# Expert weights in eight neighbouring rows to a partition, with the activations turned by columns eight apart

## The chip, the cores and the metric

One Trainium2 chip, of which the kernel uses one core. The metric is the device time of one execution in microseconds; comparisons go by the median of several executions.

## The reference

One encoder layer on x of 2048 tokens by 1024 columns, all in float32. After a mixer (latent attention beside a gated short convolution, one output projection, a gated residual), comes the part that matters here:

```
h2 = modulate(rms_norm(x, norm2_g), sh2, sc2)
g_logits = h2 @ w_rg + b_rg            # 4 groups
e_logits = h2 @ w_re + b_re            # 32 experts, 8 to a group
# best group, then the two best experts in it, with their gates
for each expert e, for the tokens that chose it:
    a = silu(xb @ w_gate[e]) * (xb @ w_up[e])     # 1024 -> 256
    y += gate * (a @ w_down[e])                   # 256 -> 1024
x = x + g2 * y ;  out = rms_norm(x, final_g)
```

sh2 and sc2 are pieces 3 and 4 of the modulation, a product of silu(c) with w_ada, plus b_ada. Each product above sums over all 1024 columns, so the order in which a sum takes its columns is free as long as both factors use the same one.

## The kernel before, in words

Six stages follow one another on the core: project, attend, mix, route, experts, combine. In all of them 1024 columns are taken as KD = 8 slices of P = 128, with slice k holding columns 128k to 128k + 127; a matrix of 1024 rows is loaded with "(k p) n -> p k n", so that partition p holds rows p, 128 + p, and so on, each of them one contiguous run in memory.

**mix** (L1236) goes through 16 tiles of 128 tokens, the middle twelve in a hardware loop. For each tile TensorE makes the output projection in two halves (L1347, 24 matmuls of 512 columns a half), the sums of squares (L1355), the turns of the tile before (`turn_x`, L1358: eight 128 x 128 transposes of the normalised tile xs, L1362, into a PSUM bank), and the router's product of the tile before that (`route`, L1366, L1370: 8 products, each shown as two matmul records of 36 columns, with the turned tile as the stationary operand). ACT copies the turned tile out (L1543). In tile 0 TensorE also sums the columns of the modulation (`modulation_columns`, L1408: 16 products with one column, 32 records, each with a block of `macc` as the stationary operand), and DVE adds the bias to them and scales the router's weights by them (`router_scale`, L1493), reading bias and norm gain from `cols`, a tile that the first stage made. In tile 1 the router's shift is made (L1418) and DVE adds it to the router's bias (L1490). ACT's DMA queue loads the router's weights and biases at the start (L1522 to L1527), ahead of ACT's first copy (L1533). The order on each engine is the program's; semaphores join them. xs is also stored to memory (xs_dram).

**route** finds groups, experts, gates and each token's rank in its expert.

**experts** (L1722) has a hardware loop over rounds (one round here) and in it one over 15 pairs of experts, with the first and last pair's halves outside it. A round takes up to 192 tokens of each expert, as 128 + 64. At its start five tables are summed by matmuls (L1920) and give the token numbers. Then:

- SP (L1772) loads gate, up and down weights of each expert, 1 MB each, with two buffers each. wg and wu wait for `up_done` of the expert that held the buffer (L1781), wd for DVE's split of the old wd (L1784).
- POOL gathers rows of xs_dram by indirect DMA: xa[0] and xb for the even expert of a pair and the 64 others (L1805, L1806, at L1792), xa[1] for the odd one (L1813), two pairs ahead of the scatter (L1796), which adds results to x2_dram.
- TensorE turns the gathered rows (`turn_even`, L1853: 16 transposes in four groups, L1863 and L1864; `turn_odd`, L1867: 8, L1874). DVE and ACT copy them out of PSUM with the modulation's scale and shift of slice k (L1946, L2080, from `modc`). `gate_up` (L1877, L1886) has 32 products per expert, shown as 64 matmul records of 192 columns, with the weights as the stationary operand; `down` (L1894) has 24 matmuls of 512 columns.
- TensorE's order in the loop (L1926): gate and up of the odd expert, two groups of turns, a half of down, two groups of turns, the rest of down, gate and up of the next even expert, the odd turns, both parts of down.

In a transpose the rows that are turned are the stationary operand, which LDWEIGHTS (engine PEld in the profile) loads; the identity moves. **combine** normalises and stores the output.

Of the kernel before, what the change touches and what calls it, by code (L numbers as in the profile page):

```python
# [8 lines left out]
P = 128  # L9
# [4 lines left out]
ALU = mybir.AluOpType  # L14
# [3 lines left out]
D = 1024  # L18
# [1217 lines left out]
def mix(nc, T, st):  # L1236


    with ExitStack() as ctx:
# [16 lines left out]
        x2, xs, xT = sb("x2", [P, 2, D]), sb("xs", [P, 2, D]), sb("xT", [P, 2, KD, P])  # L1256
        mstat, xstat = sb("mstat", [P, 2, 2, 2]), sb("xstat", [P, 2, 3])
        bank = ctx.enter_context(nc.psum_tensor("mbank", [P, 8, 512], F32))
        sums, logit_bank, turn = bank[:, 0, 0:2], bank[:, 1, 0:NR], bank[:, 2:4]
# [77 lines left out]
        def _(pe):  # L1337
# [20 lines left out]
            def turn_x(t, b):  # L1358
                pe.wait_ge(xs_ready, t + 1)
                pe.wait_ge(x_copied, t)  # L1360
                for k in range(KD):
                    ins = pe.transpose(turn[:, k // 4, (k % 4) * P:(k % 4 + 1) * P], xs[:, b, k * P:(k + 1) * P],  # L1362
                                       ident)
                ins.then_inc(x_turned, 1)
# [43 lines left out]
            def modulation_columns():  # L1408
                pe.wait_ge(ld_macc[1], 16)
                for k in range(2 * KD):  # L1410
                    ins = pe.matmul(turn[:, 0, k:k + 1], macc[:, 2 + k // 4, k % 4 * P:(k % 4 + 1) * P],
                                    cst[:, C_ONE:C_ONE + 1], start=True, stop=True)
                ins.then_inc(mod_summed, 1)
# [13 lines left out]
        def _(ve):  # L1427
# [65 lines left out]
            def router_scale():  # L1493
                ve.wait_ge(mod_summed, 2)
                ve.tensor_tensor(modc[:, 16:32], turn[:, 0, 0:16], cols[:, 24:40], ALU.add).then_inc(mod_read, 1)
                ve.wait_ge(mod_read, 2)
                ve.scalar_tensor_tensor(modc[:, 24:32], modc[:, 24:32], 1.0, cols[:, R_N2:R_N2 + 8], ALU.add, ALU.mult
                                        ).then_inc(mod_read, 1)
                ve.wait_ge(mod_read, 3)
                ve.wait_ge(ld_r, 16 * 4)  # L1500
                for k in range(KD):
                    ve.tensor_scalar(wrs[:, k], wr[:, k], modc[:, 24 + k:25 + k], None, ALU.mult)
                    ins = ve.tensor_scalar(shift[:, k], cst[:, C_ONE:C_ONE + P], modc[:, 16 + k:17 + k], None, ALU.mult)
                ins.then_inc(shift_ready, 1)
# [16 lines left out]
        def _(act):  # L1521
            act.dma_start(wr[:, :, 0:NGRP], T["w_router_group"].rearrange("l (k p) n -> p (l k) n", p=P)  # L1522
                          ).then_inc(ld_r, 16)
            act.dma_start(wr[:, :, NGRP:], T["w_router_expert"].rearrange("l (k p) n -> p (l k) n", p=P)
                          ).then_inc(ld_r, 16)
            act.dma_start(rbias[:, 0:NGRP], T["b_router_group"][0, :].partition_broadcast(P)).then_inc(ld_r, 16)
            act.dma_start(rbias[:, NGRP:], T["b_router_expert"][0, :].partition_broadcast(P)).then_inc(ld_r, 16)  # L1527

            def mixers_in(t, b):
# [192 lines left out]
def experts(nc, T, st):  # L1722

    with ExitStack() as ctx:
# [46 lines left out]
        @block.sync  # L1771
        def _(sp):  # L1772
            n_rounds = load_rounds(sp)
            wgd = T["w_exp_gate"].rearrange("l e (k p) n -> p (l e k) n", p=P)
            wud = T["w_exp_up"].rearrange("l e (k p) n -> p (l e k) n", p=P)
            wdd = T["w_exp_down"].rearrange("l e (k p) n -> p (l e k) n", p=P)
            with sp.Fori(0, n_rounds) as r:
                with sp.Fori(0, PAIRS) as ep:
                    for b in range(2):

                        sp.wait_ge(up_done, r * NEXP + ep * 2 + (b + 1))  # L1781
                        sp.dma_start(wg[:, b], wgd[:, bass.ds(ep * 2 * KD + b * KD, KD), :]).then_inc(ld_gu[b], 16)
                        sp.dma_start(wu[:, b], wud[:, bass.ds(ep * 2 * KD + b * KD, KD), :]).then_inc(ld_gu[b], 16)
                        sp.wait_ge(dlo_ready, r * NEXP + ep * 2 + (b + 1))  # L1784
                        sp.dma_start(wd[:, b], wdd[:, bass.ds(ep * 2 * KF + b * KF, KF), :]).then_inc(ld_wd[b], 16)
# [63 lines left out]
        def _(pe):  # L1849
# [3 lines left out]
            def turn_even(q, r, groups):  # L1853
# [4 lines left out]
                for g in groups:  # L1858
                    pe.wait_ge(turn_act if g % 2 else turn_dve, r * (PAIRS * 3) + q * 3 + (1 + g // 2))
                    for j in range(2):  # L1860
                        k = 2 * g + j
                        at = slice(k * P, (k + 1) * P)
                        pe.transpose(turn[:, g % 2, 2 * j * P:(2 * j + 1) * P], xa[:, 0, at], ident)  # L1863
                        ins = pe.transpose(turn[:, g % 2, (2 * j + 1) * P:(2 * j + 2) * P], xb[:, at], ident)  # L1864
                    ins.then_inc(turned, 1)

            def turn_odd(q, r):  # L1867

                pe.wait_ge(gathered_a[1], r * (PAIRS * 16) + q * 16 + 16)
                for g in range(2):  # L1870
                    pe.wait_ge(turn_act if g else turn_dve, r * (PAIRS * 3) + q * 3 + 3)
                    for j in range(4):
                        k = 4 * g + j
                        ins = pe.transpose(turn[:, g, j * P:(j + 1) * P], xa[:, 1, k * P:(k + 1) * P], ident)  # L1874
                    ins.then_inc(turned, 1)
# [362 lines left out]
```

## Time and profile before

| | |
|---|---|
| median of 3 runs | 2003.88 us |
| lowest and highest run | 1996.71, 2004.2 us |
| span of the profiled execution | 1996.9 us |
| own time of that execution beside its span | not shown |
| TensorE matmuls busy | 1804.3 us, 90% |
| DVE, ACT, POOL busy | 1181.1, 854.9, 855.0 us |
| moved by DMA | 291.05 MB, 146 GB/s in the mean |

The span is divided about so: project to 450 us, attend to 1060, mix to 1330, route to 1354, experts to 1952, combine to the end. Busy time of TensorE counts a matmul from its start to its modelled end, and matmuls overlap, so the distance from one start to the next is the better measure of its pace.

### The profile page before, as it was taken

How to read it: one execution, taken by the hardware profiler on the slowest of the kernel's cores; microseconds unless marked ns; L12 is line 12 of the kernel's file. 1: busy time of each engine (PE TensorE's matmuls, PEld its weight loads, DVE VectorE, ACT ScalarE, POOL GpSimd, SP SyncE). 2: the span in 40 equal slices, each digit the busy share in tenths (PEclk: the TensorE clock that was granted, in tenths of full speed). 3: DMA queues.
4: the chain of work that ended last, by engine and by line, in shares of the span. 5: the costliest groups of instructions: out<-in, count | busy, mean ns of one | idle time of the engine just before them, and what ended most of it. 6: DMA issues, size and time to landing. Idle time of an engine off the chain costs nothing. (4 is left out here: it accounts for less than half of the span.)

```text
span 1996.9 us, 26921 instructions
## 1 busy us (share of the span) xinstructions
PE 1804.3 (90%) x8987; PEld 1482.5 (74%) x8988; DVE 1181.1 (59%) x2015; ACT 854.9 (43%) x1520; POOL 855.0 (43%) x887
## 2 busy tenths in 40 slices
PE   2999999997999999999995999965999999999970
PEld 2777878764777777777784788854999988888960
DVE  4687889956766766666645555553444444444434
ACT  3535454326777677667684132311222222222214
POOL 0132314103888888888892111122243434434330
PEclk9999999996999999999996999977999999999995
DMA  7656555530000000000006344415899998999948
GB/s 282 197 164 185 172 163 165 147 95 0 6 9 6 9 9 6 11 7 6 11 11 218 105 157 141 143 43 189 278 268 276 279 276 270 278 276 274 272 91 336
DMA packets 216176, 291.05 MB, mean 146 GB/s; under 512 B 24373, under 2 KB 172048, under 8 KB 215834
## 3 DMA queue, kind: packets, MB, share of 16 engines
q1 hardware_dynamic: 193498, 220.60, 33.3%
q0 software_dynamic: 20224, 69.22, 13.9%
q8 instruction: 43, 0.70, 0.1%
q10 hardware_dynamic: 2368, 0.17, 0.1%
q14 instruction: 43, 0.35, 0.1%
HBM read 229.13 MB, written 60.82 MB: 145 GB/s over the span
## 5 line engine op out<-in xcount | busy, mean ns | idle before, releaser
L1212 POOL TENSOR_TENSOR plo<-KR,phi 128x512 fp32r<-128x512 f32 (+1 forms) x320 | 352.3, 1118 | 44.8 <-ACT KR L1171 44.6
L1020 DVE TENSOR_REDUCE cmax<-tbank 128x1 f32<-128x512 f32 (+2 forms) x320 | 193.4, 605 | 106.4 <-PE tbank L835 101.2
L1170 ACT ACTIVATE phi<-tbank 128x512 fp32r<-128x512 f32 (+1 forms) x320 | 170.7, 533 | 141.6 <-PE tbank L884 137.1
L387 PE MATMUL pbank<-hhi,wslhi 128*128 128x512 f32 x512 | 207.9, 406 | 6.7 <-DVE wsllo L440 6.7
L1946 DVE TENSOR_SCALAR xTe<-ebank,modcol 128x256 f32<-128x256 f32 (+1 forms) x128 | 53.7, 472 | 258.9 <-PE ebank L1864 137.6
L387 PE MATMUL pbank<-hhi,wsllo 128*128 128x512 f32 x512 | 201.9, 394 | 0.0
L387 PE MATMUL pbank<-hlo,wslhi 128*128 128x512 f32 x512 | 201.9, 394 | 0.0
L331 POOL DMA_DIRECT2D wmod<-in_w_ada x64 | 48.4, 757 | 305.2 <-DVE macc L519 295.2
L1886 PE MATMUL ebank<-xTe,wg 128*128 128x192 f32 x1024 | 171.8, 326 | 3.1 <-DVE ahi L1974 1.8
L1886 PEld LDWEIGHTS ebank<-xTe,wg 128*128 128x128 f32 x1024 | 167.9, 190 | 7.9 <-DVE ahi L1974 2.1
L1886 PE MATMUL ebank<-xTe,wu 128*128 128x192 f32 x1024 | 171.6, 326 | 0.0
L1171 ACT ACTIVATE KR<-tbank 128x512 f32<-128x512 f32 (+1 forms) x320 | 169.2, 529 | 0.0
L1886 PEld LDWEIGHTS ebank<-xTe,wu 128*128 128x128 f32 x1024 | 167.3, 190 | 0.0
L2080 ACT ACTIVATE xTe<-ebank,modcol 128x256 f32<-128x256 f32 (+1 forms) x128 | 56.7, 508 | 233.9 <-PE ebank L1864 147.1
L925 PE MATMUL tbank<-phi,VVhi 128*128 128x512 f32 (+1 forms) x320 | 134.7, 421 | 3.8 <-ACT phi L1170 3.7
L835 PE MATMUL tbank<-Khi,Qhi 96*128 96x512 f32 (+2 forms) x320 | 122.0, 384 | 5.4 <-DVE cmax L1020 5.1
L1573 POOL TENSOR_TENSOR mlo<-mixed,mhi 128x1024 fp32r<-128x1024 f32 x16 | 38.3, 2394 | 200.9 <-ACT mhi L1533 200.9
L387 PEld LDWEIGHTS pbank<-hhi,wslhi 128*128 128x128 f32 x512 | 97.7, 191 | 30.0 <-DVE wsllo L440 7.8
L883 PE MATMUL tbank<-Qhi,Klo 96*128 96x512 f32 (+1 forms) x320 | 118.2, 370 | 0.0
L903 PE MATMUL tbank<-plo,VVhi 128*128 128x512 f32 (+1 forms) x322 | 117.8, 366 | 0.3 <-POOL plo L1212 0.2
L884 PE MATMUL tbank<-Qlo,Khi 96*128 96x512 f32 (+1 forms) x320 | 117.9, 368 | 0.0
L926 PE MATMUL tbank<-phi,VVlo 128*128 128x512 f32 (+1 forms) x320 | 117.3, 367 | 0.0
(283 smaller groups left out, 3976.8 us busy)
## 6 DMA issues: line engine op xcount, KB each, us to landing
wg<-in_w_exp_gate SPq DMA_DIRECT2D x32, 1024.0 KB, 5.9
wu<-in_w_exp_up SPq DMA_DIRECT2D x32, 1024.0 KB, 9.0
wd<-in_w_exp_down SPq DMA_DIRECT2D x32, 1024.0 KB, 7.6
wraw<-in_w_in SPq DMA_DIRECT2D x60, 512.0 KB, 4.2
wmod<-in_w_ada POOLq DMA_DIRECT2D x64, 256.0 KB, 3.4
xt<-in_x SPq DMA_DIRECT2D x4, 2048.0 KB, 12.7
wada<-in_w_ada SPq DMA_DIRECT2D x4, 2048.0 KB, 18.7
mixed<-mix_dram SPq DMA_DIRECT2D x16, 512.0 KB, 4.3
```

Source lines behind the costliest of these rows:

```text
L387: ins = pe.matmul(out, w[:, S % 3, k], h[:, n % 2, k], start=k == 0 and j == 0, stop=k == KD - 1 and j == 2)
L835: pe.matmul(plain[:, chunk % 2, 0:w], Qhi[0:QKD, b, i * P:(i + 1) * P], Khi[0:QKD, b, n * 512:n * 512 + w], start=True, stop=True).then_in ...
L883: pe.matmul(out, Klo[0:QKD, b, k], Qhi[0:QKD, b, q], start=False, stop=False)
L884: pe.matmul(out, Khi[0:QKD, b, k], Qlo[0:QKD, b, q], start=False, stop=True).then_inc(scores_done, 1)
L903: ins = pe.matmul(outp[:, g % 2, first_tile(g, kt) * P:512], heads_values(VVhi, kt, b), step_of(plo, m), start=False, stop=last)
L925: pe.matmul(out, heads_values(VVhi, kt, b), step_of(phi, m), start=kt == 0, stop=False)
L926: pe.matmul(out, heads_values(VVlo, kt, b), step_of(phi, m), start=False, stop=False)
L1020: W(ve.tensor_reduce(cmax[:, i % 2, n:n + 1], plain[:, chunk % 2, 0:w], AX.X, ALU.max), plain_read)
L1170: A(act.activation(step_of(phi, m), scores[:, m % 2, j * P:512], ACT.Exp), phi_done)
L1171: A(act.activation(step_of(probs, m), scores[:, m % 2, j * P:512], ACT.Exp), exp_done)
L1212: po.tensor_tensor(step_of(plo, m), step_of(probs, m), step_of(phi, m).bitcast(F32), ALU.subtract).then_inc(plo_done, 1)
L1886: ins = pe.matmul(out[:, f * CAP:(f + 1) * CAP], w[:, b, k, f * P:(f + 1) * P], xT[:, k, cols_of[b]], start=k == 0, stop=k == KD - 1)
```

## The change

Gate and up weights are loaded with "(p k) n", so that partition p holds rows 8p to 8p + 7, one run of 8 KB in memory. Slice k of the sum is then rows k, 8 + k, 16 + k, and so on, and all that meets these weights takes the same order: the gathered rows and the mix stage's xs are turned by columns k, 8 + k, ..., (a stride of 8 floats, 32 bytes), the router's weights are loaded in the same order, and so are the modulation's columns. Bias and norm gain for them come by three more DMAs on ACT's queue into a new small tile `base`. The down weights are as before.

```diff
@@ mix
+        base = sb("base", [P, 3, KD])
@@ turn_x
-                    ins = pe.transpose(turn[:, k // 4, (k % 4) * P:(k % 4 + 1) * P], xs[:, b, k * P:(k + 1) * P],
-                                       ident)
+                    ins = pe.transpose(turn[:, k // 4, (k % 4) * P:(k % 4 + 1) * P], xs[:, b, k::KD], ident)
@@ modulation_columns
-                for k in range(2 * KD):
-                    ins = pe.matmul(turn[:, 0, k:k + 1], macc[:, 2 + k // 4, k % 4 * P:(k % 4 + 1) * P],
-                                    cst[:, C_ONE:C_ONE + 1], start=True, stop=True)
+                for h in range(2):
+                    piece = macc[:, 2 + 2 * h:4 + 2 * h].rearrange("p a n -> p (a n)")
+                    for k in range(KD):
+                        ins = pe.matmul(turn[:, 0, h * KD + k:h * KD + k + 1], piece[:, k::KD],
+                                        cst[:, C_ONE:C_ONE + 1], start=True, stop=True)
@@ router_scale
                 ve.wait_ge(mod_summed, 2)
-                ve.tensor_tensor(modc[:, 16:32], turn[:, 0, 0:16], cols[:, 24:40], ALU.add).then_inc(mod_read, 1)
+                ve.wait_ge(ld_r, 16 * 7)
+                ve.tensor_tensor(modc[:, 16:32], turn[:, 0, 0:16], base[:, 0:2].rearrange("p a k -> p (a k)"), ALU.add
+                                 ).then_inc(mod_read, 1)
                 ve.wait_ge(mod_read, 2)
-                ve.scalar_tensor_tensor(modc[:, 24:32], modc[:, 24:32], 1.0, cols[:, R_N2:R_N2 + 8], ALU.add, ALU.mult
+                ve.scalar_tensor_tensor(modc[:, 24:32], modc[:, 24:32], 1.0, base[:, 2], ALU.add, ALU.mult
                                         ).then_inc(mod_read, 1)
                 ve.wait_ge(mod_read, 3)
-                ve.wait_ge(ld_r, 16 * 4)
@@ mix, scalar
-            act.dma_start(wr[:, :, 0:NGRP], T["w_router_group"].rearrange("l (k p) n -> p (l k) n", p=P)
+            act.dma_start(wr[:, :, 0:NGRP], T["w_router_group"].rearrange("l (p k) n -> p (l k) n", k=KD)
...
+            for h in range(2):
+                act.dma_start(base[:, h], T["b_ada"][:, (3 + h) * D:(4 + h) * D].rearrange("l (p k) -> p (l k)", k=KD)
+                              ).then_inc(ld_r, 16)
+            act.dma_start(base[:, 2], T["norm2_g"].rearrange("l (p k) -> p (l k)", k=KD)).then_inc(ld_r, 16)
@@ experts, sync
-            wgd = T["w_exp_gate"].rearrange("l e (k p) n -> p (l e k) n", p=P)
+            wgd = T["w_exp_gate"].rearrange("l e (p k) n -> p (l e) (k n)", k=KD)
...
-                        sp.dma_start(wg[:, b], wgd[:, bass.ds(ep * 2 * KD + b * KD, KD), :]).then_inc(ld_gu[b], 16)
+                        sp.dma_start(wg[:, b].rearrange("p k n -> p (k n)"),
+                                     wgd[:, bass.ds(ep * 2 + b, 1), :].rearrange("p e n -> p (e n)")).then_inc(ld_gu[b], 16)
...
@@ turn_even
-                        at = slice(k * P, (k + 1) * P)
-                        pe.transpose(turn[:, g % 2, 2 * j * P:(2 * j + 1) * P], xa[:, 0, at], ident)
-                        ins = pe.transpose(turn[:, g % 2, (2 * j + 1) * P:(2 * j + 2) * P], xb[:, at], ident)
+                        pe.transpose(turn[:, g % 2, 2 * j * P:(2 * j + 1) * P], xa[:, 0, k::KD], ident)
+                        ins = pe.transpose(turn[:, g % 2, (2 * j + 1) * P:(2 * j + 2) * P], xb[:, k::KD], ident)
@@ turn_odd
-                        ins = pe.transpose(turn[:, g, j * P:(j + 1) * P], xa[:, 1, k * P:(k + 1) * P], ident)
+                        ins = pe.transpose(turn[:, g, j * P:(j + 1) * P], xa[:, 1, k::KD], ident)
```

The up weights and the router's expert weights change as the gate's and the group's do.

## Rows read from the trace of the kernel before

**Rows 1.** The page: DMA share in tenths, in 40 slices of the span.
```profile
DMA  7656555530000000000006344415899998999948
```

**Rows 2.** Busy time by stretches, the mix stage and the experts' loop.
```profile
core 0: us, PE busy (x) PEld busy (x) DVE busy (x) ACT busy (x) POOL busy (x), PEclk, DMA share, GB/s
1100.00:1325.00 225.00, 217.59 (x1152) 183.43 (x1150) 125.66 (x172) 61.52 (x100) 31.08 (x13) 0.98 0.37 128
...
1407.00:1891.00 484.00, 484.00 (x2814) 437.17 (x2814) 218.02 (x281) 113.82 (x168) 195.79 (x198) 1.00 0.93 273
```

**Rows 3.** Waits, 1350 to 1900 us: total us, times, longest. SP's queue, then TensorE's.
```profile
SPq L1785 <- DVE dlo L1963: 261.3, 29, 9.7
SPq L1782 <- PE ebank L1886: 203.2, 30, 28.2
...
PE ebank L1863 <- DMA xb<-xs_dram,ib: 9.3, 1, 9.3
```

**Rows 4.** Timeline of the experts' start: start us, us, what, idle before it.
```profile
1354.73 0.40 SPq L1782 DMA_DIRECT2D wg<-in_w_exp_gate  x1
...
1358.26 3.79 SPq L1783 DMA_DIRECT2D wu<-in_w_exp_up  x1
...
1368.92 0.96 POOL L1792 DMA_INDIRECT xb<-xs_dram,ib  x1 [0.30 <-issue]
...
1378.32 0.47 PE L1863 MATMUL ebank<-cst,xa 128*128 128x128 f32 x1 [9.30 <-DMA xb<-xs_dram,ib]
...
1383.78 0.96 POOL L1792 DMA_INDIRECT xa<-xs_dram,ia  x1 [0.81 <-POOL ib L1803]
```

**Rows 5.** Busy time by stretches, columns as in rows 2: experts' start, combine's loads.
```profile
1355.00:1379.00 24.00, 9.87 (x163) 9.39 (x164) 10.01 (x21) 0.59 (x1) 3.51 (x6) 0.64 0.94 328
1373.00:1379.00 6.00, 0.68 (x3) 0.69 (x4) 0.00 (x0) 0.00 (x0) 0.00 (x0) 0.50 0.75 297
...
1960.00:1975.00 15.00, 0.00 (x0) 0.00 (x0) 5.78 (x13) 8.28 (x19) 0.00 (x0) 0.50 1.02 410
```

**Rows 6.** L1792, the 48 gathers, from issue to landing.
```profile
DMA to landing us min/median/max: 4.1/5.5/9.2
```

**Rows 7.** Timeline of TensorE's weight loads around two groups of turns in the loop.
```profile
1402.29 5.23 PEld L1886 LDWEIGHTS ebank<-xTe,wu 128*128 128x128 f32 x32
...
1407.65 0.14 PEld L1864 LDWEIGHTS ebank<-cst,xb 128*128 128x128 f32 x1
1407.76 0.14 PEld L1863 LDWEIGHTS ebank<-cst,xa 128*128 128x128 f32 x1
...
1411.06 0.14 PEld L1863 LDWEIGHTS ebank<-cst,xa 128*128 128x128 f32 x1
1411.29 0.14 PEld L1864 LDWEIGHTS ebank<-cst,xb 128*128 128x128 f32 x1
```

**Rows 8.** Timeline of the mix stage's weight loads: modulation columns, and the router's shift.
```profile
1088.43 6.60 PEld L1411 LDWEIGHTS mbank<-cst,macc_all 128*128 128x128 f32 x32
...
1109.96 1.87 PEld L1418 LDWEIGHTS mbank<-wr,shift 128*128 128x128 f32 x16
```

**Rows 9.** Three DVE reductions by line: ns min/median/max, then starts and shapes.
```profile
L1431 DVE TENSOR_REDUCE sqs<-sq x16: 1939/2013/2026, 1068.6 to 1295.1; 128x256 f32<-128x1024 f32 x16
...
L1697 DVE TENSOR_REDUCE rank<-tmp x1: 1220/1220/1220, 1350.8 to 1350.8; 128x32 f32<-128x1024 f32 x1
...
L1671 DVE TENSOR_REDUCE low<-cand x2: 686/686/686, 1336.3 to 1340.9; 128x16 f32<-128x512 f32 x2
```

**Rows 10.** TensorE's waits in the mix stage, 1120 to 1326 us and 1109 to 1117 us.
```profile
PEld mbank L1370 <- ACT xT L1543: 9.1, 14, 4.7
...
PE mbank L1347 <- DVE rbias L1490: 2.9, 1, 2.9
```

**Rows 11.** ACT at the start of mix, timeline; and the slowest of its loads, KB and landing.
```profile
1062.41 0.56 ACTq L1527 DMA_DIRECT2D rbias<-in_b_router_expert  x1
1066.56 1.06 ACT L1533 ACTIVATE mhi<-mixed 128x1024 fp32r<-128x1024 f32 x1 [11.78 <-DMA mixed<-mix_dram]
...
rbias<-in_b_router_expert ACTq DMA_DIRECT2D x1, 16.0 KB, 12.1
```

More of the change, by code:

```diff
@@ L1521, in _ @@
         def _(act):
-            act.dma_start(wr[:, :, 0:NGRP], T["w_router_group"].rearrange("l (k p) n -> p (l k) n", p=P)
+            act.dma_start(wr[:, :, 0:NGRP], T["w_router_group"].rearrange("l (p k) n -> p (l k) n", k=KD)
                           ).then_inc(ld_r, 16)
-            act.dma_start(wr[:, :, NGRP:], T["w_router_expert"].rearrange("l (k p) n -> p (l k) n", p=P)
+            act.dma_start(wr[:, :, NGRP:], T["w_router_expert"].rearrange("l (p k) n -> p (l k) n", k=KD)
                           ).then_inc(ld_r, 16)
@@ L1773, in _ @@
             n_rounds = load_rounds(sp)
-            wgd = T["w_exp_gate"].rearrange("l e (k p) n -> p (l e k) n", p=P)
-            wud = T["w_exp_up"].rearrange("l e (k p) n -> p (l e k) n", p=P)
+            wgd = T["w_exp_gate"].rearrange("l e (p k) n -> p (l e) (k n)", k=KD)
+            wud = T["w_exp_up"].rearrange("l e (p k) n -> p (l e) (k n)", k=KD)
             wdd = T["w_exp_down"].rearrange("l e (k p) n -> p (l e k) n", p=P)
@@ L1781, in _ @@
                         sp.wait_ge(up_done, r * NEXP + ep * 2 + (b + 1))
-                        sp.dma_start(wg[:, b], wgd[:, bass.ds(ep * 2 * KD + b * KD, KD), :]).then_inc(ld_gu[b], 16)
-                        sp.dma_start(wu[:, b], wud[:, bass.ds(ep * 2 * KD + b * KD, KD), :]).then_inc(ld_gu[b], 16)
+                        sp.dma_start(wg[:, b].rearrange("p k n -> p (k n)"),
+                                     wgd[:, bass.ds(ep * 2 + b, 1), :].rearrange("p e n -> p (e n)")).then_inc(ld_gu[b], 16)
+                        sp.dma_start(wu[:, b].rearrange("p k n -> p (k n)"),
+                                     wud[:, bass.ds(ep * 2 + b, 1), :].rearrange("p e n -> p (e n)")).then_inc(ld_gu[b], 16)
                         sp.wait_ge(dlo_ready, r * NEXP + ep * 2 + (b + 1))
```

## The prediction

> **What bounds the kernel now.** I read the page first, then the busy time by stretches, then the waits of each stretch, then the timeline where a wait ended. The page has TensorE busy for 90% of the span of 1996.9 us, and its row of DMA shares [rows 1] DMA engines that fill only in the last third: that is the experts' stage, the one whose weight loads change. It would be easy to stop there and call that stage DMA bound. The busy time by stretches [rows 2] says otherwise: from 1407 to 1891 us TensorE is busy for 484.00 of 484 us at a granted clock of 1.00, with DMA at 0.93, and of the mix stage's 225 us it is busy for 217.59, with DMA at 0.37. The waits settle which of two full resources is the bound [rows 3]. In all of the experts TensorE waits once for a DMA, 9.3 us, and that is the first gather. The load queue itself waits for TensorE and DVE, 203.2 and 261.3 us in all: each weight load is issued because a buffer came free, and it lands in time. So the experts' loop goes at TensorE's pace, and what TensorE is asked to do there decides; faster loads have nothing to shorten but that first wait.
>
> **Weight loads, gate and up.** Bytes stay; runs grow from 1 KB (256 floats) to 8 KB. Inside the loop I cost this at nothing: the cover is TensorE's own stream. At the start it is worth something. Six loads are issued from 1354.73 us on, the issue of the fifth takes 3.79 us as if the queue were full, and the gather of xb, issued at 1368.92, lands only when TensorE starts at 1378.32 [rows 4]. From 1355 to 1379 us the engines moved 328 GB/s, 7.9 MB in all; loads in 4 KB rows at the end of the kernel run at 410 [rows 5]. At that rate the 7.9 MB take 19.2 us and not 24, so at most 4.8 us less, less what wd, in 4 KB rows already, can't give back: I take 4 us. The ends are 0, if large runs bring nothing, and 5.3 us, the shortest gather having taken 4.1 us from issue to landing [rows 6] (1368.9 + 4.1 = 1373.0 against 1378.3). In the loop a gather has more time than it needs: the next pair's is issued at 1383.78 [rows 4] and used before 1407.65 [rows 7], 24 us against 9.2 for the slowest.
>
> **The turned rows.** Here the change meets the bound. The slice of gathered rows is the stationary operand, loaded by LDWEIGHTS, and it now reads 128 floats 32 bytes apart. In the loop the weight loads of turns start 0.11 us apart (1407.65, 1407.76 [rows 7]). A turn's matmul of 128 columns and its weight load of 128 columns could each set that. The router's shift tells: its matmuls have 36 columns and still 16 weight loads fill 1.87 us, (1.87 - 0.19) / 15 = 0.112 us apart [rows 8]. So a contiguous weight load of 128 floats takes a slot of about 0.11 us by itself, with no slack beside the turn's matmul; what striding adds to it goes on the path. There are 24 turns a pair, 384 in the experts, and 128 in the mix stage.
>
> What does striding add? No TensorE row shows it. The nearest row that does is on DVE [rows 9]: a reduction of 1024 floats read one after the other takes 1220 ns and one of 512 takes 686, so 1.04 ns each and a fixed 0.15 us, while L1431 reads 1024 floats 512 bytes apart in 1939 ns at the least and 2013 in the median, 1.74 to 1.81 ns each. [...] Nor is DVE's number free of doubt, since its reduction has groups of four. I take 223 ns, since it is the only measured price of a strided read here, and I have found no row of an engine that reads with such a stride for free. [...]
>
> Sum in the experts. Eight turns follow the up product, whose matmuls stand 0.16 us apart (5.23 us of weight loads for 32 [rows 7]), so the first of them costs only 223 - 161 = 62 ns: 7 x 0.116 + 0.062 = 0.87 us. The second eight follow matmuls 0.23 us apart (1411.06 to 1411.29 [rows 7]), which hide the first: 0.81. The odd expert's eight: 0.87. Pairs 1 to 15 pay 15 x 1.68 = 25.3, the odd turns 16 x 0.87 = 14.0, and the first sixteen turns run at the low clock, where the slot is twice as long already, 0.2 us (as in the modulation columns, below): 0.2 in all. **39.5 us.**
>
> Mix stage. 8 turns a tile, 0.93 us, 16 times, 14.9. Part is hidden: before L1370 TensorE's weight loads wait 9.1 us in 14 times for ACT's copy, the longest 4.7 [rows 10], and a later arrival shortens these waits, so thirteen times 0.34 absorb 4.4 and the longest 0.9. The turns of tile 0 are followed by a wait of 2.9 us for rbias [rows 10], which absorbs 0.9 more. **8.7 us.** What is late next is the product after the turns.
>
> Modulation columns: 32 weight loads in 6.60 us, (6.60 - 0.33) / 31 = 0.202 us apart at the low clock [rows 8]; 223 ns makes that 0.7 us more, all on the path, since the next product starts when they end. If the clock's cycles double instead, 6.5.
>
> **The small parts.** Three more DMAs on ACT's queue: the last of the four now there ends at 1062.97, three more of 0.6 us each end at 1064.8, and ACT's next work waits for the mixed load to 1066.56 [rows 11]. That load is the cover, 1.8 us longer than needed; with it gone the three cost their 1.8 us. They carry 12 KB in 384 pieces; their packets beside the mixed load I cost at 0 (bound: as much again as the cover, 1.8). The router's weights come in as many pieces as before, one for each row and array. DVE's wait for seven loads moves ahead of its first modulation step; behind it are only the scales of the router, and those loads, issued by 1064.8 and landing in at most 12.1 us [rows 11] as the router's biases do, are there by 1077, against 1095.0 when the columns are summed for which DVE waits (1088.43 + 6.60 [rows 8]). The columns are read from another tile at the same size: 0. SP issues as many DMAs as before, POOL too; neither queue is passed by anything.
>
> Total: 39.5 + 8.7 + 0.7 - 4 = **+44.9 us**, 1996.9 to 2041.8 for the profiled span. No time of that execution beyond its span is shown; the median of the three runs, 2003.88, lies 7.0 above it, the fastest 0.2 below. I put the sum on the median, since that is what is compared: **2048.8 us**.
>
> **Bounds of this case.** High: 1.81 ns a float (125 ns more a turn) gives 42.4 and about 9.8; weight loads that double in cycles give 6.5 in the modulation columns and 3.4 in the first turns; nothing won at the start: +62, 2066. Low: DVE's ratio, (2013 - 160) / (1220 - 160) = 1.75, on 109 ns: 82 ns a turn, 27.3 + 4.8 + 4.5 - 4 = +32.6, with 5.3 us won at the start +31.3, 2035.
>
> **Rivals.** [...] Chance 0.30.
> Second: striding costs part, 40 ns a turn: 46 groups of seven in the loop 12.9 us, the mix stage about 0.4 since its waits absorb 0.32 us a tile, start -4: 2013. Chance 0.06, on the border of what can be told.
> [...] Chance 0.05.
> That the loads don't get faster at all adds 4 us to the first case and is in its range.
>
> **How the numbers follow.** The forecast's case has 0.59. A difference of 0.5%, 10 us, is about what a measurement of this kernel can tell. Faster by more: the third rival, 0.05. Slower by more: 0.59 and half of the second, 0.62. Same: 0.30 and the other half, 0.33. The likeliest case's own range is 2035 to 2066; 8 in 10 needs the first rival, so the range is 1998 to 2066.
>
> **What would show it.** Turns' weight loads 0.22 us apart in the loop and the matmul's time no different; two experts in some 35.8 us where they take 33.3; SP's waits longer, DMA's share near 0.8; TensorE's wait for xb near 5 us. [...]

## The result, and the profile after

The changed kernel takes 2006.57 us in the median of 12 runs (2003.81 to 2008.31), the kernel before 1999.21 in 12 runs beside it (1995.7 to 2004.2). The ratio is 1.0039, 95% interval [1.0029, 1.0048]: slower by 0.4%, some 8 us. The forecast was 2048.8 us. The profiled execution has its own time, 2008.02 us, 1.9 above its span of 2006.1; the span of before was 1996.9.

The page of the changed kernel, two of its rows (the first answers to [rows 1]):

```profile
DMA  7656555520000000000006244414888898988848
DMA packets 159264, 291.06 MB, mean 145 GB/s; under 512 B 24805, under 2 KB 106944, under 8 KB 150730
```

The last third reads mostly 8 where it read mostly 9, with packets down from 216176 to 159264.

The busy time by stretches, mix stage and experts' loop, with the columns of [rows 2]:

```profile
1100.00:1325.00 225.00, 220.79 (x1150) 186.47 (x1150) 127.36 (x179) 61.44 (x99) 33.48 (x14) 0.98 0.37 128
1407.00:1891.00 484.00, 484.00 (x2809) 438.36 (x2808) 218.55 (x281) 113.95 (x169) 192.69 (x196) 1.00 0.88 274
```

The mix stretch is a little fuller (220.79 us against 217.59), since another part of the stage falls into it. In the loop the larger runs free the DMA engines (0.93 to 0.88) and nothing else: the bytes per second are the same, and TensorE goes on being busy for 484.00 of 484 us at almost the same pace. The turns' weight loads there (start, us, engine), to be held against [rows 7]:

```profile
1415.96 0.19 PEld L1871 LDWEIGHTS ebank<-cst,xa 128*128 128x128 f32 x1
1416.12 0.19 PEld L1872 LDWEIGHTS ebank<-cst,xb 128*128 128x128 f32 x1
1416.23 0.19 PEld L1871 LDWEIGHTS ebank<-cst,xa 128*128 128x128 f32 x1
1416.34 0.19 PEld L1872 LDWEIGHTS ebank<-cst,xb 128*128 128x128 f32 x1
```

Each load takes 0.19 us where it took 0.14, but within a group they still start 0.11 us apart, and that spacing is what TensorE pays. So the forecast's 116 ns a turn are not there. The 8 us come from somewhere else. I cut both spans at seven points that every kernel here passes: the issue of the first `mixed` load, ACT's first copy of it (mhi), start and end of the modulation columns, the turns of tile 0, SP's first load of gate weights, the first odd turns (behind the first gate and up products), the end. Both kernels were profiled a second time, and the table holds the distances in us (those to turns are to their matmuls).

| | load issued at | to mhi | to columns | columns | to turns of tile 0 | to first gate load | to first odd turns | to the end |
|---|---|---|---|---|---|---|---|---|
| before | 1060.65 | 5.91 | 21.89 | 6.66 | 16.67 | 242.95 | 39.56 | 602.61 |
| before, again | 1061.89 | 5.75 | 21.62 | 6.31 | 16.99 | 243.45 | 39.36 | 603.33 |
| changed | 1062.30 | 10.69 | 21.55 | 7.75 | 17.39 | 243.43 | 39.64 | 603.35 |
| changed, again | 1061.54 | 11.15 | 21.04 | 7.74 | 17.17 | 243.54 | 39.60 | 603.32 |

The first column varies by an us or two from one of these executions to the next, ahead of anything that the change touches. From there to the first gate load the two pairs differ by 6.7 and 6.5 us: 4.8 and 5.4 before mhi, 1.1 and 1.4 in the columns, the rest small. The 39.5 us to the odd turns and the 603 to the end are the same within 0.8. **The loss lies in the start of the mix stage, and the start of the experts, where a gain was forecast, gives none.**

ACT's queue in the changed kernel, the timeline of the mix stage's start (start, us, engine, what, idle before it):

```profile
1062.30 0.68 ACTq L1525 DMA_DIRECT2D wr<-in_w_router_group  x1
1063.01 0.95 ACTq L1527 DMA_DIRECT2D wr<-in_w_router_expert  x1
1063.99 3.81 ACTq L1529 DMA_DIRECT2D rbias<-in_b_router_group  x1
1067.84 1.21 ACTq L1530 DMA_DIRECT2D rbias<-in_b_router_expert  x1
1069.08 2.27 ACTq L1532 DMA_DIRECT2D base<-in_b_ada  x2
1071.38 1.39 ACTq L1534 DMA_DIRECT2D base<-in_norm_g  x1
1072.99 1.06 ACT L1540 ACTIVATE mhi<-mixed 128x1024 fp32r<-128x1024 f32 x1 [16.57 <-issue]
```

In [rows 11] the queue was free at 1062.97 and the copy waited for its load to 1066.56. Now the third issue alone takes 3.81 us, the queue is free at 1072.77, and the copy waits for "issue", that is for the queue.

The start of the experts in the changed kernel, to be held against [rows 4]:

```profile
1365.41 0.39 SPq L1791 DMA_DIRECT2D wu<-in_w_exp_up  x1
...
1377.30 0.96 POOL L1801 DMA_INDIRECT xb<-xs_dram,ib  x1 [0.30 <-issue]
...
1384.55 0.47 PE L1871 MATMUL ebank<-cst,xa 128*128 128x128 f32 x1 [6.95 <-DMA xb<-xs_dram,ib]
...
1390.04 7.67 PE L1894 MATMUL ebank<-xTe,wg 128*128 128x192 f32 x32 [1.29 <-ACT xTe L2088]
```

SP's fifth issue no longer stalls (0.39 us against 3.79), and TensorE waits 2.3 us less for the gather (6.95 against 9.3). But the first gate product takes 7.67 us. Before, the same row took 5.46:

```profile
1383.79 5.46 PE L1886 MATMUL ebank<-xTe,wg 128*128 128x192 f32 x32 [1.29 <-ACT xTe L2080]
```

The granted clock in those stretches, first of before, then of the changed kernel (columns of [rows 2]):

```profile
1383.70:1389.20 5.50, 5.41 (x33) 5.42 (x34) 0.00 (x0) 0.00 (x0) 1.90 (x2) 1.00 0.56 176
```
```profile
1385.00:1390.00 5.00, 3.51 (x16) 2.55 (x14) 1.99 (x4) 2.04 (x4) 0.30 (x2) 0.50 0.00 0
1390.00:1398.00 8.00, 7.96 (x35) 7.96 (x36) 0.00 (x0) 0.19 (x1) 1.90 (x2) 0.72 0.44 133
```

At 0.50 the product's weight loads start 0.32 us apart, up to 1394.6 us, and 0.163 apart once the clock is at 1.00; that part at half pace gives back 2.2 us.

### The profile page after: what moved, and what is told of

It is laid out like the page before. It is cut to its first block and busy times, and to the rows that moved or that the text cites. A ratio compares the mean times of both kernels' runs of the same rounds, so it can differ in the third digit from the quotient of the medians.

```text
span 2006.1 us, 26924 instructions
## 1 busy us (share of the span) xinstructions
PE 1808.0 (90%) x8987; PEld 1488.0 (74%) x8988; DVE 1180.2 (59%) x2015; ACT 854.2 (43%) x1520; POOL 855.1 (43%) x887
## 5 line engine op out<-in xcount | busy, mean ns | idle before, releaser
L1212 POOL TENSOR_TENSOR plo<-KR,phi 128x512 fp32r<-128x512 f32 (+1 forms) x320 | 352.7, 1120 | 44.7 <-ACT KR L1171 44.5
```

The costliest lines, as they stand in the source:

```text
L1212: po.tensor_tensor(step_of(plo, m), step_of(probs, m), step_of(phi, m).bitcast(F32), ALU.subtract).then_inc(plo_done, 1)
```

## The experiments

Fifteen runs beside the result's. Where a ratio is given, it is against the kernel before on the same chip, with its interval; the others are single runs read by their profiles. The columns of the table above are named in italics.

### The start of the mix stage

**base_on_act_alone**: the three new loads alone, in the kernel before.

```diff
+            for h in range(2):
+                act.dma_start(base[:, h], T["b_ada"][:, (3 + h) * D:(4 + h) * D].rearrange("l (p k) -> p (l k)", k=KD)
+                              ).then_inc(ld_r, 16)
+            act.dma_start(base[:, 2], T["norm2_g"].rearrange("l (p k) -> p (l k)", k=KD)).then_inc(ld_r, 16)
```

> The kernel before, with only the change's three loads of bias and gain added at the end of ACT's queue (into a tile that nothing reads; DVE waits for seven loads, not four). Measured distance: from the issue of the first mixed load on SP to ACT's first copy of it (mhi), 5.9 us before and 10.7 us after the change. Theory Q (the three loads alone hold ACT's queue): 10 to 11 us, and the whole kernel 4 to 5 us longer than before. Rival O (the router's weights in the new order are what fills the queue, the three loads only stand behind it): 5.9 to 6.5 us, less than 1 us longer. Rival V (the start of the mix stage varies by itself): anything, with no relation to the edit.

Ratio 0.9999 [0.9988, 1.001]. Its queue:

```profile
1061.97 0.60 ACTq L1527 DMA_DIRECT2D rbias<-in_b_router_group  x1
...
1063.16 1.49 ACTq L1530 DMA_DIRECT2D base<-in_b_ada  x2
1064.68 0.54 ACTq L1532 DMA_DIRECT2D base<-in_norm_g  x1
1065.51 1.53 SPq L1301 DMA_DIRECT2D mixed<-mix_dram  x1
1066.71 1.06 ACT L1538 ACTIVATE mhi<-mixed 128x1024 fp32r<-128x1024 f32 x1 [11.75 <-DMA mixed<-mix_dram]
```

*To mhi* 5.86 us: the three loads fit under the cover, as the forecast had it. By themselves they cost nothing.

**base_on_sp** and **router_loads_on_pool**: the changed kernel with the three loads, or all seven, on another queue.

```diff
-            act.dma_start(base[:, 2], T["norm2_g"].rearrange("l (p k) -> p (l k)", k=KD)).then_inc(ld_r, 16)
+            sp.dma_start(base[:, 2], T["norm2_g"].rearrange("l (p k) -> p (l k)", k=KD)).then_inc(ld_r, 16)
```
```diff
-            act.dma_start(wr[:, :, 0:NGRP], T["w_router_group"].rearrange("l (p k) n -> p (l k) n", k=KD)
+            po.dma_start(wr[:, :, 0:NGRP], T["w_router_group"].rearrange("l (p k) n -> p (l k) n", k=KD)
```

The other two of base move with the one shown, to SP behind its loads of macc; and the other six move with the router's group weights, to POOL, where they stand ahead of its first mlo (the expectation below says behind it; the edit and the trace, issues from 1062.24 us and mlo at 1068.55, have them ahead).

> The changed kernel, with the three loads of bias and gain issued by SP behind the modulation's last load and not by ACT; the router's weights stay in the new order on ACT's queue. Theory Q: distance from mixed load to mhi back to 5.9 to 6.5 us, the kernel 4 to 5 us shorter than the changed one (about 2002 to 2003 where that has 2006.6). Rival O: 9 us or more, no gain of more than 1 us.

> The changed kernel with all seven loads (router weights, router biases, bias and gain) issued by POOL behind its first subtraction; ACT issues none. Both Q and O: the distance from mixed load to mhi is 5.9 us or a little less, and the kernel 4 to 5 us shorter than the changed one. If ACT's queue is not what holds mhi, the distance stays above 9 us. POOL's second subtraction and the modulation's first step on DVE may come later by the landing of these loads, at most 1 us of it on the path.

Ratios 1.0024 [1.0014, 1.0035] and 1.0022 [1.0012, 1.0033]. With the three loads away from ACT the long issue stays, 3.59 us, and *to mhi* falls to 6.81, between what the two theories expected. With all seven away it is 5.55. So the stall belongs to the router's weights, and the three loads cost only because they stand behind it. The profiled run of the second adds up to 0.9 us more than before up to the first gate load, less than the 3 to 4 us by which its median is above before's. But that execution is the fastest of its twelve (2001.11 us against a median of 2004.18), so its profile can't show what the others lose, and it stays open.

**router_whole_runs**: the changed kernel with the router's weights loaded as one run to a partition, into tiles of their own, and joined by two copies on POOL.

```diff
-            act.dma_start(wr[:, :, 0:NGRP], T["w_router_group"].rearrange("l (p k) n -> p (l k) n", k=KD)
+            act.dma_start(wrg[:].rearrange("p k n -> p (k n)"),
+                          T["w_router_group"].rearrange("l (p k) n -> p (l k n)", k=KD)
...
+            po.tensor_copy(wr[:, :, 0:NGRP], wrg[:]).then_inc(wr_joined, 1)
+            po.tensor_copy(wr[:, :, NGRP:], wre[:]).then_inc(wr_joined, 1)
```

> The changed kernel with the router's weights loaded in whole runs (128 bytes and 1 KB to a partition) into two tiles of their own, which POOL copies together; the three loads of bias and gain stay on ACT's queue. Only the split of every run into eight pieces of 16 or 128 bytes on the SBUF side is gone. Theory O (the new order makes these two loads slow, 8.5 to 16.9 us to landing, because memory holds one run where SBUF has eight pieces): issue of the third load 0.6 us and not 3.8, distance from mixed load to mhi 5.9 us, the kernel 3 to 5 us shorter than the changed one, as with all of them on POOL (ratio 1.002). Rival (the order in memory itself is slow): mhi stays 9 us or more behind.

Ratio 1.0013 [1.0004, 1.0022], *to mhi* 6.16. The view of DMA issues (KB each, median us from issue to landing), first of the changed kernel, then of this one:

```profile
wr<-in_w_router_expert ACTq DMA_DIRECT2D x1, 128.0 KB, 16.9
wr<-in_w_router_group ACTq DMA_DIRECT2D x1, 16.0 KB, 8.8
```
```profile
wre<-in_w_router_expert ACTq DMA_DIRECT2D x1, 128.0 KB, 4.8
wrg<-in_w_router_group ACTq DMA_DIRECT2D x1, 16.0 KB, 1.8
```

Before the change the same 128 KB landed in 8.5 us:

```profile
wr<-in_w_router_expert ACTq DMA_DIRECT2D x1, 128.0 KB, 8.5
```

The pieces are as many and as small as then (ACT's queue has 2800 packets in the changed kernel and in base_on_act_alone, which keeps the old order); what changed is that a partition's eight are now neighbours in memory while they lie apart in the tile. That order on ACT's queue takes twice the time and blocks the queue behind it; on POOL's queue the same load landed in 6.9 us. Why the order does this no run shows.

### The start of the experts

**loads_alone** and **turns_alone**: one half of the change each, in the kernel before. Each pairs rows in one order with columns in the other. The up weights and the other turns change as the lines shown.

```diff
-            wgd = T["w_exp_gate"].rearrange("l e (k p) n -> p (l e k) n", p=P)
+            wgd = T["w_exp_gate"].rearrange("l e (p k) n -> p (l e) (k n)", k=KD)
```
```diff
-                        pe.transpose(turn[:, g % 2, 2 * j * P:(2 * j + 1) * P], xa[:, 0, at], ident)
+                        pe.transpose(turn[:, g % 2, 2 * j * P:(2 * j + 1) * P], xa[:, 0, k::KD], ident)
```

> The kernel before with only the gate and up loads of the change (runs of 8 KB); turns and router as before, so the sums of gate and up pair other rows with other columns and the experts' results are of no use; routing and all counts are the same. Theory L (faster loads shorten only the first gather's wait): from SP's first expert load to the first turn 21.4 us (before 23.6), loop unchanged at TensorE's pace, DMA share of the loop 0.88 (before 0.93), in all 2 us less than before, or nothing if the clock comes back later. Rival C (the clock takes it back as a rule): the first gate product lasts 7.4 us and not 5.2, so that the loop begins no sooner than before.

> The kernel before with only the experts' 384 turns strided by eight (gate and up weights loaded as before, so the experts' results are of no use). The changed kernel showed weight loads of turns still 0.11 us apart, each 189 ns long and not 140. Theory F (a strided weight load keeps its slot, its 50 ns are latency): loop from the odd turns of pair 0 to the last odd turns 0.4 to 0.7 us longer than before's 513.4 us, nothing more. Rival P (the slot was kept only because something else had become shorter with the new loads): the turns stand 0.12 us or more apart here and the loop is over 5 us longer. DVE's price, of the prediction, would be 39.5 us.

The loads: ratio 0.9991 [0.9979, 1.0002]. The first turn stands 21.6 us behind the first gate load in place of 23.6, and then

```profile
1382.37 7.29 PE L1888 MATMUL ebank<-xTe,wg 128*128 128x192 f32 x32 [1.39 <-ACT xTe L2082]
```

*to first odd turns* it is 39.52 again. The turns: 1999.51 us, loop busy 484.00 with x2811 products, spacing 0.11 us: nothing. So the 2 us won by the loads is real, and in this execution, too, the low clock (0.50 from 1372.5 to 1386.1 us) takes it back.

Whether the early gather is what keeps the clock low is another question. In all six profiles with the new loads, the turns as transposes and nothing in the wait, TensorE waits 7.0 to 7.5 us for the gather and the clock is back at 1.00 some 9 to 10 us after the first turn. With the old loads it waits 8.5 to 9.3 us, and the clock is back after 4 to 4.5 us in five profiles, but after 9.5 to 10 in three, those of dve_sum_strided, router_operand_strided and router_operand_two_apart, further down. Their first gate product takes 7.3 to 7.5 us as well; in dve_sum_strided, behind a wait of 9.13 us:

```profile
1385.71 7.50 PE L1887 MATMUL ebank<-xTe,wg 128*128 128x192 f32 x32 [1.29 <-ACT xTe L2081]
```

So a slow first gate product isn't peculiar to the new loads, and that they cause it isn't shown.

**before_kept_busy** and **changed_kept_busy**: thirty products with the identity, whose result nobody reads, in TensorE's wait for the first gather; in the kernel before, and in router_whole_runs.

```diff
+                for _ in range(30):
+                    pe.matmul(turn[:, 0, 0:P], ident, cst[:, C_ONE:C_ONE + P], start=True, stop=True)
                 turn_even(0, r, range(4))
```

> The kernel before with 30 idle products (128 columns, each two records, 0.21 us, 6.4 us in all) on TensorE between the last table and the first turns, so that it does not stand still while the first gather is under way. All four kernels with the new loads, whose wait is 7 us, showed the first gate product at 7.2 to 7.7 us; the two with the old ones, whose wait is 9, at 5.46. Theory K (the clock falls because TensorE stands still, and the moment at which it returns decides the first products' pace): no stretch at 0.50 before the first turns, turns 0.11 us apart and not 0.21, 1.7 us less than before. Rival: the clock falls all the same, nothing gained, or the products delay the turns.

> The kernel of router_whole_runs with the same 30 idle products. Theory K: first turns 0.11 us apart (1.7 us less) and first gate product 5.4 us and not 7.3 (2 us less), so 3.5 to 4 us less than router_whole_runs and about the time of the kernel before, 1.000. If the slow first gate product came from the new loads themselves (its weights still arriving, or their layout), it stays at 7.2 us or more.

Ratios 1.0002 [0.9993, 1.001] and **0.9989 [0.9979, 0.9998]**, the lowest ratio here, with a median of 1998.98 us where router_whole_runs has 2002.54. Its experts' start:

```profile
1370.54 6.96 PE L1940 MATMUL ebank<-cst 128*128 128x128 f32 x60
1378.33 0.35 PE L1877 MATMUL ebank<-cst,xa 128*128 128x128 f32 x1 [0.82 <-issue]
1378.52 0.28 PE L1878 MATMUL ebank<-cst,xb 128*128 128x128 f32 x1
1378.63 0.28 PE L1877 MATMUL ebank<-cst,xa 128*128 128x128 f32 x1
...
1382.59 5.46 PE L1900 MATMUL ebank<-xTe,wg 128*128 128x192 f32 x32 [1.29 <-ACT xTe L2098]
```

The clock is at 1.00 from 1370 us on, the turns start 0.11 us apart in place of 0.21 and the gate product takes 5.46 us: *to first odd turns* 36.46, some 3.1 less than in the changed kernel. In the kernel before, the gather lands 2.64 us after the last of the thirty, the turns fall back to the low clock (0.50, 0.21 us apart), and it is 39.41, against the 1.7 us less that was expected. Here the two are worth something only together: the early gather and the clock.

**changed_again** and **before_again** are both kernels once more, with the distances in the table.

> The changed kernel once more, for a second profile: if the slow start of mix (mhi 10.7 us behind the mixed load) and the slow first gate product (7.7 us) belong to the change, both come back; if they were chance of one execution, at least one is gone.

> The kernel before once more: mhi 5.9 us behind the mixed load and a first gate product of 5.5 us, if these belong to it.

Times 2007.05 and 2000.64 us. The stall, the longer columns and the slow gate product (7.30 us) come again, and so do the equal 39.5 us behind the first gate load.

### The price of the stride

**dve_sum_strided**: DVE's sum L1448 of the kernel before walks its 1024 floats in steps of 512 bytes.

```diff
-                ve.tensor_tensor(x2[:, b], x2[:, b], xin[:, b], ALU.add)
+                ve.tensor_tensor(x2[:, b].rearrange("p (k n) -> p n k", k=KD), x2[:, b].rearrange("p (k n) -> p n k", k=KD),
+                                 xin[:, b].rearrange("p (k n) -> p n k", k=KD), ALU.add)
```

> The kernel before with DVE's sum of x2 and xin (L1448, 1024 floats) walked in steps of 512 bytes on both operands and the result. If DVE's slow reduction was slow by its stride, as the prediction took it: 1224 ns becomes 1.9 us or more. If it was slow by its groups of four: 1224 ns stays.

```profile
L1448 DVE TENSOR_TENSOR x<-x,xin 128x1024 f32<-128x1024 f32 x16 | 39.6, 2477 | 0.6
```

2477 ns a sum against 1225: on DVE the price is real and the stride doubles the time of this sum. It runs beside other work; the kernel takes 2002.93 us.

**router_operand_strided**: the kernel before, with the stationary operand of the router's products (L1370, L1418) 32 bytes apart.

```diff
-                    ins = pe.matmul(logit_bank, xT[:, b, k], wrs[:, k], start=k == 0, stop=k == KD - 1)
+                    ins = pe.matmul(logit_bank, xT[:, b, :, k], wrs[:, k], start=k == 0, stop=k == KD - 1)
...
-                    ins = pe.matmul(logit_bank, shift[:, k], wr[:, k], start=k == 0, stop=k == KD - 1)
+                    ins = pe.matmul(logit_bank, shift[:, :, k], wr[:, k], start=k == 0, stop=k == KD - 1)
```

> The kernel before with the router's stationary operands (xT and shift) laid out so that their weight loads read 128 floats 32 bytes apart. [...] Prediction's price (a strided read takes 1.74 ns on any engine): 16 fill 3.5 us. [...] The modulation columns of the changed kernel (0.238 for 0.202 us apart, at the low clock) hint at a slot one sixth longer: 2.2 us. ACT's copy of 1024 floats, now written with a stride, shows what that costs ACT: 1.0 us if nothing, 1.8 at DVE's price.

**2070.2 us.** The groups by line (busy us, mean ns of one, idle before them), first of before, then of this kernel:

```profile
L1370 PEld LDWEIGHTS mbank<-wrs,xT 128*128 128x128 f32 x256 | 32.6, 206 | 10.7 <-ACT xT L1543 10.6
```
```profile
L1370 PEld LDWEIGHTS mbank<-wrs,xT 128*128 128x128 f32 x256 | 62.1, 334 | 26.0 <-ACT xT L1543 26.0
L1418 PEld LDWEIGHTS mbank<-wr,shift 128*128 128x128 f32 x16 | 3.9, 334 | 0.0
```

The shift's sixteen loads (1.87 us in [rows 8]) fill 3.88 us, so the slot is (3.88 - 0.33) / 15 = 0.236 us against 0.112: 1.85 ns a float, nearly the forecast's 1.74. The 272 loads make 272 x 0.124 = 34 us. ACT's copy into the strided tile takes 2033 ns in place of 1010, and TensorE's loads wait 15 us longer for it. The other 21 or so aren't itemised. The clock's part in them is argued, not measured: it is at 0.50 in the 2 us behind each of the 17 strided groups and takes the next products with it:

```profile
1122.00:1123.00 1.00, 1.00 (x6) 1.00 (x5) 0.42 (x1) 0.00 (x0) 0.00 (x0) 0.79 0.00 0
1123.00:1124.00 1.00, 1.00 (x4) 0.90 (x4) 0.20 (x1) 0.00 (x0) 0.00 (x0) 0.50 0.42 78
1124.00:1126.00 2.00, 2.00 (x6) 1.52 (x5) 0.00 (x0) 0.00 (x0) 0.00 (x0) 0.50 0.59 223
```

So the forecast's price exists on TensorE, and yet the turns don't pay it. Three more kernels ask what decides.

**turns_as_products** and **turns_as_products_strided**: the experts' turns as ordinary fp32 products with the identity, in the kernel before and in the changed one. The lines shown are the second's.

```diff
-                        pe.transpose(turn[:, g % 2, 2 * j * P:(2 * j + 1) * P], xa[:, 0, k::KD], ident)
+                        pe.matmul(turn[:, g % 2, 2 * j * P:(2 * j + 1) * P], xa[:, 0, k::KD], ident, start=True, stop=True)
```

> The kernel before, with the 24 turns of a pair in the experts written as ordinary fp32 products with the identity in place of transposes, operands contiguous as before. It is the control of the next kernel. An ordinary fp32 product shows two records (two weight loads), a transpose one. Both theories: 16 weight loads for 8 turns, 0.11 us apart, the weight load about 190 ns as in the router's product and not 140; 24 x 0.11 us more a pair, so 16 x 2.6 = 42 us more, about 2042 us.

> The changed kernel, with the same turns, 32 bytes apart, written as ordinary fp32 products. Theory T (the kind of the load decides: a strided load for a transpose keeps its slot, one for an ordinary fp32 product does not): spacing 0.236 us as in the router's product with a strided operand, so 16 x 24 x 2 x 0.236 = 181 us in place of the control's 84, and about 2006 + 42 + 97 = 2145 us, more if the granted clock falls behind them. Rival M (the number of moving columns decides: 128 columns hide the load, 36 or 1 do not): spacing 0.11 as in the control, about 2049 us.

2038.87 and **2146.21 us**, within 4 us of theory T; rival M falls for ordinary products. The odd turns' loads, first of the contiguous kernel, then of the strided one:

```profile
1426.19 1.92 PEld L1874 LDWEIGHTS ebank<-cst,xa 128*128 128x128 f32 x16
```
```profile
1448.37 3.89 PEld L1882 LDWEIGHTS ebank<-cst,xa 128*128 128x128 f32 x16
```

The same rows, the same stride, the same 128 moving columns: as ordinary products their loads stand 0.237 us apart, as transposes 0.11.

That doesn't mean that a transpose's load reads with a stride for free. Where TensorE comes out of a wait, no earlier turn stands in the way of a group's second load. The first turns of the experts, first of the kernel before, then of the changed one:

```profile
1378.31 0.18 PEld L1863 LDWEIGHTS ebank<-cst,xa 128*128 128x128 f32 x1 [9.46 <-issue]
1378.38 0.23 PEld L1864 LDWEIGHTS ebank<-cst,xb 128*128 128x128 f32 x1
```
```profile
1384.55 0.18 PEld L1871 LDWEIGHTS ebank<-cst,xa 128*128 128x128 f32 x1 [7.11 <-issue]
1384.64 0.20 PEld L1872 LDWEIGHTS ebank<-cst,xb 128*128 128x128 f32 x1
```

0.065 us with neighbouring floats, 0.092 with the stride; every such pair at the start of the experts, in every run with transposes, lies at 0.060 to 0.066 or at 0.090 to 0.093. At the router's product, behind the same kind of wait, it is 0.108 and 0.215. So the stride makes a transpose's load slower too, but both values are under the 0.11 us at which turns follow one another: something else sets the turns' pace, and the longer load hides beneath it. The other part of a turn is its matmul of 128 columns, and that this is what sets the pace is an inference: no run has transposes with fewer columns.

**router_operand_two_apart**: as router_operand_strided, with a step of 8 bytes.

```diff
-                    ins = pe.matmul(logit_bank, xT[:, b, k], wrs[:, k], start=k == 0, stop=k == KD - 1)
+                    ins = pe.matmul(logit_bank, xT[:, b, k // 2, :, k % 2], wrs[:, k], start=k == 0, stop=k == KD - 1)
```

> The kernel before, with the operand of the router's products 8 bytes apart where the earlier one had 32. [...] Rival S (any step but that of one float has the price): 0.236 us apart, 3.9 us for sixteen, and about 2070 us.

2003.54 us, and

```profile
L1370 PEld LDWEIGHTS mbank<-wrs,xT 128*128 128x128 f32 x256 | 34.5, 213 | 11.4 <-ACT xT L1543 11.3
L1418 PEld LDWEIGHTS mbank<-wr,shift 128*128 128x128 f32 x16 | 2.0, 196 | 0.0
```

The slot is (1.96 - 0.20) / 15 = 0.117 us, so rival S falls: a step of 8 bytes costs ordinary products 5 ns a load, one of 32 bytes 124. At which step between the two the price begins no run shows. A transpose's load pays for the 32 bytes too (0.065 to 0.092 us), and its turn pays nothing: who prices the load alone charges the turns for nothing.

## Why the prediction was wrong, point by point

**What bounds the kernel**: right. The loop stayed at TensorE's pace, and its DMA engines' share fell without moving it.

**The turned rows** ("I take 223 ns, since it is the only measured price of a strided read here"): this step failed, and with it 39.5 of the 44.9 us. The price was right in size, 236 ns for ordinary fp32 products against the 223 taken from DVE, but it was charged to transposes, whose slot stayed at 0.11 us; measured, the stretch from the first odd turns to the end costs 0 to 0.7 us more. The 223 ns (128 x 1.74) and the 116 more a turn, from which the 39.5 and the 8.7 us are added up, were the author's estimate from DVE, and no run shows either for a turn. The step that could have been doubted stood beside it: the slot of 0.112 us was taken from L1418, an ordinary product, and carried over to the transposes because both numbers were alike. But a contiguous load of a transpose lasts 0.14 us [rows 7], one of the shift 0.19, the number that the working subtracted from the 1.87 of [rows 8]. Two kinds of load with the same slot and different lengths are two kinds. What failed is "a slot of about 0.11 us by itself, with no slack beside the turn's matmul": a transpose's load can follow another after 0.065 us, 0.092 with the stride, and has slack enough for it. The first rival, striding at no cost to TensorE, with a chance of 0.30, had this outcome for the turns; it is false for ordinary products, which pay 1.85 ns a float.

**Mix stage**, 8.7 us for the turns: the same failure: from the turns of tile 0 to the first gate load 0.1 to 0.5 more.

**Modulation columns**, 0.7 us: right in kind. They are ordinary products, so they pay, some 7.7 us in every kernel with the new order; before, they took 6.66 and 6.31, and 3.97 in the run of base_on_act_alone, where the clock was higher (a mean of 0.92 against 0.53 before). The groups of the changed kernel, and the clock of base_on_act_alone in the columns:

```profile
L1413 PEld LDWEIGHTS mbank<-cst,macc_all 128*128 128x128 f32 x32 | 7.7, 334 | 0.0
```
```profile
1088.75:1092.70 3.95, 3.95 (x35) 3.95 (x34) 3.79 (x4) 0.00 (x0) 0.00 (x0) 0.92 0.17 44
```

(7.7 - 0.33) / 31 = 0.238 us, at a mean clock of 0.70, the same slot as the router's operand had at 0.83; within the group, too, the loads stand 0.24 us apart at 1.00 and at 0.50: the clock doesn't enter. The change cost the columns 1.1 to 1.4 us here, and 3.8 where the clock would have been high. The form of the term, a time for each load (0.7 us in all) and not a doubled slot (6.5), was right. The low bound has 4.5 us for the same columns, six times the forecast's own term, against 1.1 to 1.4 measured.

**"The router's weights come in as many pieces as before"**, costed at 0: this failed too, and it makes most of the loss. As many pieces, but in another order in memory: 8.5 us became 16.9, the issue behind them 0.60 became 3.81, and the mix stage starts about 5 us later. No bound was put on it at all.

**The cover of 1.8 us for three issues of 0.6**: right by itself (base_on_act_alone), wrong behind a stalled queue, where the same three took 3.7 us.

**The start, 4 us won**: the gather's wait fell by 1.6 to 2.4 us, half the term and within its bounds of 0 and 5.3. That it would then reach the end was the error: in both profiles of the changed kernel and in loads_alone it was given back in the gate product, at the low clock (7.67, 7.30 and 7.29 us against 5.46, with the clock at 0.50 for the first 4 us or so). That the change itself brought the low clock isn't shown, since three kernels with the old loads had it too. The third rival, a clock kept high at the experts' start, with a chance of 0.05, saw it as a gain on its own; in changed_kept_busy it came with the wait filled.

By the two pairs of the table, in the mean: 5.1 (to mhi) - 0.5 (to the columns) + 1.3 (columns) + 0.5 (to the turns of tile 0) + 0.3 (the rest of the mix stage and the route stage) + 0.2 (the experts' start, about 2 won and 2 given back) + 0.4 (to the end) = 7.2 us before rounding, against 7.4 between the medians. The forecast had the direction and six times the size, and the direction was largely luck: nearly all of what it added up isn't there, and 5.1 of the 7.2 us come from a term that it put at 0.

## What to carry to other kernels

A price of a strided read is a price of one kind of instruction: on this chip a 32-byte step doubles the slot of an ordinary fp32 product's weight load (0.112 to 0.236 us), one of 8 bytes hardly lengthens it (0.117), and the turns, transposes of 128 columns, stay at 0.11 with 32 bytes, since their shorter load (0.092) has slack beneath another pace; so where a stride is needed, put it on the transposes, and keep the step in ordinary products at 8 bytes. When a weight order changes, price every load that takes the new order along, the small ones at the head of a queue first: the 144 KB of the router cost more than the 64 MB of the experts. And a wait that is shortened where TensorE idles at the low clock (0.50) need not be a gain (2 us won and 2 given back here): look at when the clock comes back, in more than one execution.

## What was not expected of the hardware

That a transpose's load is shorter than an ordinary product's (0.065 against 0.108 us behind a wait), so that the stride's price (0.092 against 0.215) hides in the one and shows in the other. That one load in pieces, contiguous in memory and apart in the tile, holds up ACT's queue for 3.8 us where the opposite order doesn't, and that one run to a partition lands 3.5 times as fast (4.8 against 16.9 us). That the strided load's slot is the same, 0.24 us, at either clock. And that a stretch of such loads is followed by a clock of 0.50 although the profile shows TensorE busy all through it (3.80 of 3.80 us at 1119.30 to 1123.10 in router_operand_strided, the clock at 0.50 from 1122.6 to 1126.0).
